# ScalarE copies the exchanged queries and the doubled keys in place of twenty on-chip transfers

## What was changed

The twenty transfers go, and ACT copies the same data with ACTIVATE instructions (function Copy) from group to group of partitions. The queries take eight steps, one for each entry of QUERY_STEPS, behind the split in the named turn and unit: steps 0 to 3 (q_a's second turn, units 3 to 6) copy the first four query tiles, one copy each for one group of 32 partitions; steps 4 to 7 (gk's units 1 to 3 and kv_a's unit 0) copy the last four tiles, two copies each. The keys take four parts, behind the splits in the last four units of kv_a, of four copies each (32 partitions, two tiles). A copy counts 1 on its semaphore, so the rotation waits for 12 and for 16. The diff:

```diff
-EARLY_QUERIES, QUERY_MOVES, KEY_MOVES = 6, 8, 12
+EARLY_QUERIES, QUERY_MOVES, KEY_MOVES = 6, 12, 16
+QUERY_STEPS = (("q_a", 1, 3), ("q_a", 1, 4), ("q_a", 1, 5), ("q_a", 1, 6),
+               ("gk", 0, 1), ("gk", 0, 2), ("gk", 0, 3), ("kv_a", 0, 0))
...
-def swap_queries(sp, k):
...
-def double_keys(sp, k):
...
+def act_swap_queries(act, k, step):
+
+    act.wait_ge(k.evacuated, end_pair(k.plan.s["q_a"]) - (2 if step < 4 else 0))
+    to = step % 4 * 32
+    rows, source = slice(to, to + 32), slice(to ^ 32, (to ^ 32) + 32)
+    moves = (((4, EARLY_QUERIES - 4, SWAPPED + 4), (EARLY_QUERIES, 8 - EARLY_QUERIES, SWAPPED_LATE))
+             if step >= 4 else ((0, 4, SWAPPED),))
+    for first, count, place in moves:
+        act.activation(k.PR[rows, place:place + count, :],
+                       k.PR[source, O_A + first:O_A + first + count, :],
+                       ACT.Copy).then_inc(k.queries_swapped, 1)
+
+
+def act_double_keys(act, k, part):
+
+    act.wait_ge(k.evacuated, k.plan.s["kv_a"].pair0 + 1)
+    parity, half = part // 2, part % 2
+    first = DOUBLED + 2 * parity
+    for to in (0, 32):
+        for place, source in ((first, to), (first + 1, to ^ 32)):
+            act.activation(k.PR[64 * half + to:64 * half + to + 32, place:place + 5:4, :],
+                           k.PR[64 * parity + source:64 * parity + source + 32, K_A:K_A + 2, :],
+                           ACT.Copy).then_inc(k.keys_doubled, 1)
...
-        if r == k.plan.unit_load[s["q_b"].unit0 - 1]:
-            swap_queries(sp, k)
-        if r == k.plan.unit_load[s["q_b"].unit0 + 6]:
-            double_keys(sp, k)
...
                 split_ahead(act, k, stage, i, b * stage.per_pair + q, last, act_split)
+                if (stage.name, i, b * stage.per_pair + q) in QUERY_STEPS:
+                    act_swap_queries(act, k, QUERY_STEPS.index((stage.name, i,
+                                                                b * stage.per_pair + q)))
+                if stage.name == "kv_a" and b == 1:
+                    act_double_keys(act, k, q)
...
-    dve.wait_ge(k.queries_swapped, 16 * QUERY_MOVES)
+    dve.wait_ge(k.queries_swapped, QUERY_MOVES)
...
-        dve.wait_ge(k.keys_doubled, 16 * KEY_MOVES)
+        dve.wait_ge(k.keys_doubled, KEY_MOVES)
```

## The computation

```
q_a, k_a, v_a, q_b, k_b, v_b, gk_lr, og_b, g_a, g_b = split(h @ w_in)
q_a, k_a = rope(q_a), rope(k_a)        # 16 query heads, 4 key heads of 64
o_a = sliding_window_attention(q_a, k_a, v_a, sinks)
gk  = log_sigmoid(gk_lr @ w_gk_up + b_gk) / 16
o_b = gated_linear_attention(q_b, k_b, v_b, gk)

def rope(x):                           # x1, x2: the halves of a head, 32 features each
    return concat(x1 * cos - x2 * sin, x2 * cos + x1 * sin)
```

## Baseline

| | |
|---|---|
| time, median of 3 runs | 2533.58 us (2531.94 to 2535.62) |
| the profiled execution | 2537.06 us, its span 2535.3 us |
| PE busy | 2512.7 us, 99% of the span |
| DVE busy | 1951.4 us, 77% |
| ACT busy | 1295.6 us, 51% |
| mean granted TensorE clock | 0.995 of full speed |
| transfers | 560.86 MB, mean 221 GB/s |

### One profiled run, no edit

How to read it: one execution, slowest core, us unless ns; L and a number is a source line. 1 busy time by engine, 2 the same in 40 slices (tenths; PEclk the granted TensorE clock), 3 DMA queues, 4 the chain that set the end, 5 groups by cost and what they waited for, 6 DMA issues and landing times.

```text
span 2535.3 us, 35294 instructions
## 1 busy us (share of the span) xinstructions
PE 2512.7 (99%) x13886; PEld 2158.5 (85%) x13886; DVE 1951.4 (77%) x2789; ACT 1295.6 (51%) x1762; POOL 8.4 (0%) x84
## 2 busy tenths in 40 slices
PE   9999999999999999999999999999999999999998
PEld 8888888888888887888788888888888888888886
DVE  7788777887877778676677887886888887788855
ACT  7645556554555555445445455544644443444443
POOL 0000000000000000000000000000000000000000
PEclk9999999999999999999999999999999999999999
DMA  8688555778755576865576888888566679976664
GB/s 283 205 291 279 158 168 154 251 250 291 248 155 173 152 239 216 239 196 171 165 216 198 290 290 280 272 266 278 143 196 188 187 227 306 281 208 198 191 209 141
DMA packets 528472, 560.86 MB, mean 221 GB/s; under 512 B 17793, under 2 KB 455202, under 8 KB 527922
## 3 DMA queue, kind: packets, MB, share of 16 engines
q1 hardware_dynamic: 528306, 558.60, 70.6%
HBM read 554.32 MB, written 2.11 MB: 219 GB/s over the span
## 4 chain that ended last, share of the span: by engine, by line
PE 93%; DVE 3%; ACT 1%; DMA 1%; SPq 1%; issue 0%; DVEq 0%; ACTq 0%
PE ACC L544 46%; PE ACC L549 23%; PE ACC L492 7%; PE ACC L494 7%; PE ACC L493 7%; DVE WL L621 1%; DMA RAW<-in_w_out 1%; PE SC L1375 1%; ACT WH L612 1%; PE OU L1426 1%; PE SC L1393 0%; DMA RAW<-in_w_mem_kv 0%; PE ACC L517 0%; PE OU L1923 0%; PE OU L1415 0%
## 5 line engine op out<-in xcount | busy, mean ns | idle before, releaser
L544 PE MATMUL ACC<-XH,WH 128*128 128x512 f32 x5296 | 1678.6, 398 | 1.1 <-DVE XH L1024 0.6
L612 ACT ACTIVATE WH<-RAW 128x1024 fp32r<-128x1024 f32 (+1 forms) x852 | 896.8, 1057 | 1055.9 <-PE ACC L549 670.2
L621 DVE TENSOR_TENSOR WL<-RAW,WH 128x1024 fp32r<-128x1024 f32 (+1 forms) x852 | 1032.7, 1220 | 449.9 <-ACT WH L612 447.0
L549 PEld LDWEIGHTS ACC<-XH,WL 128*128 128x128 f32 x5296 | 997.0, 188 | 236.1
L549 PE MATMUL ACC<-XH,WL 128*128 128x256 f32 x5296 | 1042.8, 278 | 0.0
L544 PEld LDWEIGHTS ACC<-XH,WH 128*128 128x128 f32 x5296 | 811.3, 189 | 12.7 <-issue 6.6
L2146 DVE SCALAR_TENSOR_TENSOR RAWMOD<-RAWMOD,CSILU 128x1024 f32<-128x1024 f32 x192 | 234.0, 1219 | 1.4 <-DMA RAWMOD<-in_w_mod_t 1.1
L492 PE MATMUL ACC<-WH,XH 128*128 128x512 f32 x384 | 151.0, 393 | 0.0
L493 PE MATMUL ACC<-WL,XH 128*128 128x512 f32 x384 | 149.6, 389 | 0.0
L494 PE MATMUL ACC<-WH,XH 128*128 128x512 f32 x384 | 149.5, 389 | 0.0
L492 PE MATMUL ACC<-WH,AH 128*128 128x512 f32 x352 | 136.9, 389 | 0.0
(11 more groups left out here) (291 smaller groups left out, 1412.0 us busy)
## 6 DMA issues: line engine op xcount, KB each, us to landing
RAW<-in_w_in SPq DMA_DIRECT2D x408, 512.0 KB, 4.6
RAWMOD<-in_w_mod_t SPq DMA_DIRECT2D x192, 512.0 KB, 5.1
RAW<-in_w_up SPq DMA_DIRECT2D x176, 512.0 KB, 4.7
RAW<-in_w_out SPq DMA_DIRECT2D x96, 512.0 KB, 5.2
RAW<-in_w_down SPq DMA_DIRECT2D x88, 512.0 KB, 5.0
RAW<-in_w_mem_kv SPq DMA_DIRECT2D x32, 512.0 KB, 4.8
RAW<-in_w_branch_gla SPq DMA_DIRECT2D x32, 512.0 KB, 4.9
RAW<-in_w_branch_attn SPq DMA_DIRECT2D x16, 512.0 KB, 4.9
```

The costliest lines, as they stand in the source:

```text
L544: return pe.matmul(bank, k.WH[:, w % RING, kc, cols], x, start=tile == 0, stop=False)
L549: return pe.matmul(bank[:, 0:T], k.WL[:, w % RING, kc, cols], x[:, 0:T], start=False, stop=tile == tiles - 1)
L612: act.activation(k.WH[:, slot, :, 0:width], k.RAW[:, r % RAWS, :, 0:width], ACT.Copy).then_inc(k.hi_ready, 1)
L621: dve.tensor_tensor(k.WL[:, slot, :, 0:width], k.RAW[:, k.plan.unit_load[unit] % RAWS, :, 0:width], k.WH[:, slot, :, 0:width].bitcast(F32) ...
```

## On the chip

Change in run time: +0.34%.

| | before | changed | ratio, 95% interval |
|---|---|---|---|
| first comparison, 11 runs each | 2532.73 us (2531.53 to 2535.84) | 2542.10 us (2539.30 to 2547.18) | 1.0034 (1.0026 to 1.0042) |
| again on another occasion, 5 runs | 2533.25 us (18 runs) | 2543.59 us (2539.53 to 2545.19) | 1.0038 (1.0026 to 1.0051) |

The change makes the kernel 8.6 to 9.6 us slower by the two ratios (9.4 and 10.3 by the medians), clear of noise. The forecast was +5.0 us and 2538.6; the median of 2542.10 lies 0.1 above the range's upper end.

What follows compares the result with a forecast made beforehand. TensorE, busy 99% of the span, was taken to bound the kernel. The terms 3.9 - 0.4 + 1.5 gave +5.0 us, added to the three-run median for 2538.6 us; range 2535.0 to 2542.0.

Steps and rivals of the forecast that it cites:

- What decides is split 5: ScalarE's split 5 for q_b, delayed by key copies to 1084.78, holds back VectorE's rotation and so TensorE's scores.
- The price of a copy: On ScalarE, each 32-partition copy of 512 elements takes 0.53 us, with 0.1 us overlap; the 16 key copies 8.5 us.
- a rival at 0.10: On ScalarE, a copy costs 0.63 us, adding 1.6 us over 16 key copies; 2540.2 us, chance 0.10.
- the forecast +3.9 at the scores: In q_b, the first window scores start at 1089.6 instead of 1085.67, 3.9 us later.
- One wait of 0.6 us at a unit's start: In q_b's unit 3, TensorE stalls 0.6 us for split 3's late low half; included in the 3.9.
- The rotation without the transfer: On VectorE, the key rotation takes 2.32 us without its 1.08 us transfer wait, against 3.40 before.
- Given back, -0.4: Behind the scores, probabilities are ready before TensorE wants them, so the 0.39 us wait before the first transposes goes.
- The clock, +1.5: Behind the scores, after 3.5 us idle, TensorE's clock drops to 1.2 GHz for 3.5 us, costing 1.5 us.
- The longer fall: Rival behind the scores: the clock stays low twice as long, 2.9 us for a 6.4 total; 2540.0 us, chance 0.20.
- The queries at 0: In q_a, gk and kv_a, the 12 query copies (8.0 us) fit ScalarE's idle time, cost 0, 1.4 us left.
- The chances for slower (0.50) and within 0.2% (0.45): For the whole kernel: slower by over 0.2% 0.50, within 0.2% 0.45, faster by over 0.2% 0.05.

Runs made afterwards that it cites:

- the keys alone: Changed kernel with only the 16 key copies on ScalarE, the eight query transfers back on SyncE; 2544.87 us, 1.0045 to the kernel before.
- the rotation moved ahead: Changed kernel with VectorE's first rotation ahead of the subtraction of q_b's split 5, not behind it; 2541.28 us, 1.0027 to the kernel before.
- the queries alone: Changed kernel with only the 12 query copies on ScalarE, the twelve key transfers back on SyncE; 2532.20 us, 1.0001 to the kernel before.
- the last version: Changed kernel with only six one-tile key copies before the first rotation, twelve in q_b's second turn; 2531.94 us, 0.9995 to the kernel before.
- the twelve copies: Changed kernel with the straight key copies 64 partitions wide, 12 key copies instead of 16; 2538.74 us, 1.0021 to the kernel before.
- the same-group copies: Changed kernel with each key copy reading the partition group it writes, so keys are wrong; 2541.62 us, 1.0029 to the kernel before.
- filled wait: Changed kernel with 14 unused matmuls on TensorE in the wait for the rotated keys; 2540.23 us, 1.0025 to the kernel before.

## Afterwards

### Why the prediction came out as it did

The mechanism was right. One term of the sum was sized too small, and a second fall of the clock was missing from it. The median came within 0.1 us of the range only because the median that I added to, 2533.58 of three runs, lay 0.85 above that of eleven; the change itself cost 8.6 us or more where the sum said 5.0.

- *The place.* "What decides is split 5": confirmed by the order in the traces, by the keys alone carrying the loss, and by the rotation moved ahead, which gave back 1.13 of a forecast 1.1 us. That the transfers cost nothing but the two small waits is shown for the queries' eight by the queries alone (ratio 1.0001) and for all twenty by the last version's 0.9 us.
- *The price of a copy, the term that failed.* I took 0.53 us, "with the overlap of 0.1 us that the splits show too", and gave 0.63 without overlap as a rival at 0.10. Measured are 0.65, and the splits and the high half's copy beside the copies lose their overlap as well. The queue from split 0 to split 5 was worked out at 13.7 us and measured 16.2. Of those 2.5 us the copies have 1.9, where the rival had 1.6, and their neighbours the rest. They turn the forecast +3.9 at the scores into the measured +6.3. The Trainium skill's page ScalarE: Activation LUTs, What ACT_TABLE_LOAD costs, says that back-to-back activations overlap by about 93 ns; by it 0.53 would have stood. The traces agree for neighbours with the same first partitions (0.52 to 0.54 us apart), and not for the others (0.65). That narrow copies are not cheaper was right, and the 64-partition copy shows it once more.
- *The stall's parts.* One wait of 0.6 us at a unit's start was forecast; there are two, 0.64 and 1.24, from the same dearer queue. The rotation without the transfer took 2.22 us (1083.73 to 1085.95) for 2.32.
- *Given back, -0.4.* The transposes' wait is gone. With the clock kept up the scores-to-L1415 time fell by 0.6.
- *The clock, +1.5.* This was right where it was looked for: 1.5 to 1.6 us (14.64 - 13.09 in the first execution) in four of the five executions with a fall behind the scores. In the fifth, the changed kernel's second, it stayed low for twice as long and cost 2.6 (15.66 - 13.09). The longer fall, given as a rival, is so a part of the scatter; how often it comes, five executions can't tell. It did not fall in the two with copies of all keys that idled least before the scores (0.68 and 2.77). What was missing is the fall at 1793 to 1797 us, worth 1.4 us, which no step foresaw: "From 1100 us on nothing changes its order" was true, and the time there changed even so.
- *The queries at 0, with 1.4 us left before GKL is read.* The cost is 0, but less was left: GKL is summed at 1046.7, done at 1047.1, and read at 1047.7, so 0.6 us were left, near the 0.7 that the prediction gave for 0.63 us a copy.
- *Sum.* 6.3 - 0.6 + 1.55 = 7.3 us in the stretch, and 1.4 later, 8.7 in the first profiled execution, whose span shows only 2.7 because its earlier stages were 6.0 us shorter, with fewer falls of the clock and other waits. Set against the forecast's 3.9 - 0.4 + 1.5, nearly two thirds of the miss is the copies' price. The chances for slower (0.50) and within 0.2% (0.45) followed the sum to the line between them; the dearer copy alone would have moved it clear of it. (One small slip beside the sum: against a wait-free 1085.5 the scores at 1089.6 are 4.1 us late, not 4.0.)

Open is why the fall near 1795 comes. Its place is the start of up0, where PE idles 1.29 and 0.75 us in all the kernels alike. Of the five profiled executions with a fall behind the scores four have it (the changed kernel twice, the keys alone, the twelve copies; not the same-group copies), of the five without (before, queries alone, filled wait, rotation first, last version) none. That the first fall sets up the second was not tried.

### What to carry to other kernels

A transfer between partition groups that is issued early takes no time of the engine that feeds TensorE (here the twenty cost TensorE 0.6 to 0.9 us), while the same copy on that engine stands in front of everything behind it in its list. Work out the queue up to the first instruction that TensorE waits for, not the engine's busy share (ScalarE's is 52%). If you copy there, copy only what the next consumer reads, as wide in partitions as the layout allows, and put the rest where the engine rests. Compare a stretch between two fixed instructions when falls of the clock elsewhere move the total by more than the edit.

### What the runs showed of the hardware

- Consecutive activations on ScalarE overlap by 0.1 us only if input and output start at the same partitions as in the one before: 0.52 to 0.54 us apart against 0.64 to 0.65 for 512 elements, and 1.09 against 0.95 for a wide split followed by a copy into another group. A copy of 512 elements took 0.63 us on 32 and 0.62 on 64 partitions.
- Idle times of 3.88 and 3.91 us before the scores came with 3.5 and 6.9 us at the lower clock, and those of 3.25 and 3.64 us with a fall too; 2.77 us did not in its one execution. Before the matmuls at 558 waits of 1.83, 1.86 and 2.10 us came with a fall and one of 2.26 us did not, so the length of one wait doesn't decide alone. 14 matmuls in the wait before the scores kept the clock up and saved some 3 us.
